# Ordering the adaLN weight loads one place earlier in a shared four-slot staging ring (two hybrid decoder layers)

### Which function is being tuned?

```python
def _mixer_layer(x, c, positions, norm_pre, norm_post, w_ada, b_ada, w_in, conv_w, gn_gain, w_out):
    mod = jax.nn.silu(c) @ w_ada + b_ada                 # (1, 3 * 2048)
    shift, scale, gate = jnp.split(mod, 3, axis=-1)
    h = _rmsnorm(x, norm_pre) * (1.0 + scale[:, None, :]) + shift[:, None, :]
    z = h @ w_in                                         # (256, 2048) @ (2048, 14336)
    gb, gcin, u, g_c, q, k, v, g_r = jnp.split(z, offs, axis=-1)
    y_conv = gb * _causal_short_conv(gcin * u, conv_w) * jax.nn.silu(g_c)
    ...                                                  # rope on q and k, retention, group norm
    y_ret = ret * jax.nn.silu(g_r)
    o = jnp.concatenate([y_conv, y_ret], axis=-1) @ w_out  # (256, 4096) @ (4096, 2048)
    return x + gate[:, None, :] * _rmsnorm(o, norm_post)

def reference(...):
    for l in range(2):                                   # DEPTH
        x = _mixer_layer(x, c, positions, ...)
    return x
```

### Which lines change?

In the list of loads, the ada or gate chunk that belongs to chunk n now stands ahead of the weight chunk n, where it stood behind it. The slot of a load is its place in the list modulo four, so slots and the tenants that a load waits for move with it. The order in which ScalarE, VectorE and TensorE do their work is as before, and so is every transfer's size.

```diff
     for n, c in enumerate(CH):
-        table.append(("w", n, 0))
         for m, at in enumerate(ADA_CHUNKS):
             if n in at:
                 table.append(("ada", m, at.index(n)))
         if c.out and c.g in GATE_CHUNKS:
             table.append(("gate", NB * c.l + c.j, GATE_CHUNKS.index(c.g)))
+        table.append(("w", n, 0))
         table += [("front", k, kc) for k, kc in front_loaded(n)]
```

### What does the profiler show before the change?

The page is one execution under the profiler, slowest core; times in us unless marked ns, Lnnn a source line. Parts: engine busy times, 40 slices in busy tenths (PEclk is TensorE's granted clock), DMA queues, the critical chain, the costliest instruction groups (busy, mean ns, idle before and its releaser), DMA issues. The chain is left out here.

```text
span 1717.7 us, 18986 instructions
## 1 busy us (share of the span) xinstructions
PE 1687.9 (98%) x7747; PEld 1379.0 (80%) x7747; DVE 1145.9 (67%) x1266; ACT 728.0 (42%) x804; POOL 51.9 (3%) x94
## 2 busy tenths in 40 slices
PE   6999999999999999999999999999999999999998
PEld 4667788888888888888888888888888888888886
DVE  2667868888678778777776455546545555577776
ACT  4444444534444444344454434344444444444342
POOL 4000000000000000000000000000000000000000
PEclk9999999999999999999999999999999999999999
DMA  9989865898798789878865666566556656678784
GB/s 341 380 301 329 291 204 175 292 301 279 242 305 292 247 300 306 309 276 280 290 196 173 201 214 196 175 207 217 186 186 206 220 185 190 207 266 294 281 286 172
DMA packets 233654, 429.25 MB, mean 250 GB/s; under 512 B 8664, under 2 KB 50024, under 8 KB 232800
## 3 DMA queue, kind: packets, MB, share of 16 engines
q1 hardware_dynamic: 225888, 408.97, 70.0%
q10 hardware_dynamic: 7680, 19.07, 4.0%
HBM read 417.57 MB, written 2.10 MB: 244 GB/s over the span
## 5 line engine op out<-in xcount | busy, mean ns | idle before, releaser
L845 DVE TENSOR_TENSOR w_lo<-stage,w_hi 128x1024 fp32r<-128x1024 f32 x574 | 697.3, 1222 | 471.7 <-ACT w_hi L632 469.0
L632 ACT CAST w_hi<-stage 128x1024 fp32r<-128x1024 f32 x574 | 601.6, 1052 | 937.8 <-PE Z L1302 810.5
L1300 PE MATMUL Z<-w_hi,H 128*128 128x512 f32 x1784 | 702.8, 394 | 5.6 <-DVE part L1045 3.8
L1302 PE MATMUL Z<-w_hi,H 128*128 128x512 f32 x1784 | 695.6, 390 | 0.0
L1301 PE MATMUL Z<-w_lo,H 128*128 128x512 f32 x1784 | 694.9, 390 | 0.0
L1300 PEld LDWEIGHTS Z<-w_hi,H 128*128 128x128 f32 x1784 | 335.1, 188 | 82.2 <-DVE part L1045 8.1
L1302 PEld LDWEIGHTS Z<-w_hi,H 128*128 128x128 f32 x1784 | 335.1, 188 | 70.9
L1301 PEld LDWEIGHTS Z<-w_lo,H 128*128 128x128 f32 x1784 | 335.4, 188 | 67.9
L866 DVE SCALAR_TENSOR_TENSOR acc<-stage,c_silu,acc 128x512 f32<-128x512 f32 x240 | 180.2, 751 | 6.8
L1300 PE MATMUL Z<-w_hi,YC 128*128 128x512 f32 x256 | 102.0, 399 | 0.0
L1300 PE MATMUL Z<-w_hi,YR 128*128 128x512 f32 x256 | 100.6, 393 | 0.0
(11 more groups left out here) (162 smaller groups left out, 727.7 us busy)
## 6 DMA issues: line engine op xcount, KB each, us to landing
stage<-in_w_in SPq DMA_DIRECT2D x186, 1024.0 KB, 5.2
stage<-in_w_ada SPq DMA_DIRECT2D x64, 1024.0 KB, 5.4
stage<-in_w_out SPq DMA_DIRECT2D x64, 1024.0 KB, 5.4
stage<-in_w_in SPq DMA_DIRECT2D x74, 512.0 KB, 4.7
front_stage<-in_w_ada SPq DMA_DIRECT2D x24, 1024.0 KB, 11.3
front_last_stage<-in_w_ada SPq DMA_DIRECT2D x8, 1024.0 KB, 12.1
behind<-R ACTq DMA_DIRECT2D x14, 448.0 KB, 3.5
taps<-in_conv_w ACTq DMA_DIRECT2D x18, 256.0 KB, 6.2
```

Of the source, the lines that this page charges most:

```text
L632: N.copy(w_bufs(n, h)[0], stage[:, slot_of(n), 2 * h:2 * h + 2, :]).then_inc(s_hi, 1)
L845: V.tensor_tensor(lo, stage[:, slot_of(n), 2 * h:2 * h + 2, :], hi.bitcast(F32), ALU.subtract)\
L1300: T.matmul(z[:, i, :], hh, wh, start=ch.first and a == 0, stop=False)
L1302: ins = T.matmul(z[:, i, :], hl, wh, start=False, stop=stop)
```

### What were the times without the change?

| what | value |
|---|---|
| measured time, median of 3 runs | 1719.67 us (1719.62 to 1719.72) |
| the profiled execution: its time, its span | 1719.67 us, 1717.7 us |
| PE busy | 1687.9 us (98%) |
| DVE busy | 1145.9 us (67%) |
| ACT busy | 728.0 us (42%) |
| DMA, mean rate | 250 GB/s |
| ACT `w_hi` casts waiting for PE | 810.5 us, 490 times |
| ACT `w_hi` casts waiting for a load of `w_in` | 97.9 us, 26 times |

### What was predicted before the run?

The prediction took TensorE to bound the kernel where the change acts, with next to nothing to gain. Some 1.5 us of gaps added to 1719.7 us gave 1721.2 us, range 1719.2 to 1728.0.

### What happened to the run time?

The edit cost 0.52% of the run time.

| | kernel before | changed kernel |
|---|---|---|
| measured time, median of 4 | 1719.64 us (1717.96 to 1719.72) | 1727.90 us (1726.98 to 1730.20) |
| ratio, 95% interval | | 1.0052 (1.0040 to 1.0064) |
| span of the profiled execution | 1717.7 us | 1727.6 us |
| DVE, ACT busy | 1145.9, 728.0 us | 1142.7, 720.5 us |

The changed kernel is 0.5% slower. It lies within the range of the prediction by a hair (1728.0) but far from its centre, and a slowdown of over 0.2% had been given less of a chance (0.35) than a difference within 0.2% (0.62).

The account below looks back on a forecast made before the run.

Parts of the forecast that it names:

- no difference of note: Whole kernel: 1719.7 + 1.5 = 1721.2 us forecast; a time within 0.2% of the kernel before had chance 0.62.
- Nothing to gain, since TensorE is busy all the time behind 200 us: TensorE behind 200 us: busy 100.00 us of 100 at full clock, so the change can only keep it fed or open gaps.
- The load four places on waits for the ada chunk's work as well, 3.11 us more: Load queue: the load four places behind waits for the ada chunk's four VectorE steps, not chunk n's subtractions, 3.11 us more.
- The ring of cast half chunks in front of TensorE absorbs 5.7 us: Before TensorE: three ready half chunks, 8.0 us, less cast and subtraction of 1.05 and about 1.25 us, leave 5.7 us.
- A cast that came 2.81 us late was absorbed in full, and such lateness adds to the new one: 2.81 + 3.11 = 5.9 us: Late load at 631 us: its 2.81 us were absorbed; with 3.11 us added, lateness is 5.9 us against 5.7 absorbable.
- Weight loads come 2.8 us late for a pair of ada chunks and about 5 us for three in a row: Neighbouring ada chunks: pairs 2.8 us late, absorbed; three in a row (60 to 62, 78 to 80) about 5 us late.
- landings of up to 9.7 us: Loads right behind an ada load in the list share the engines with it: landing takes 5.4 us, up to 9.7.
- A few gaps of under 1 us, some 1.5 us in sum: TensorE: a few gaps of under 1 us each called likely, some 1.5 us in sum.
- The strongest way to be slower: gaps of a microsecond in most of the 16 groups, 1732 us: Ada and gate groups: added lateness exceeds 5.7 us, gaps recur, about 1732 us; slower by over 0.2% had chance 0.35.

### Why was the prediction wrong, and where it was right?

The kernel became slower, 1727.90 us for 1719.64 us (ratio 1.0052, 1.0040 to 1.0064), where 1721.2 us and "no difference of note" had been called likeliest. In the profiled executions it lost 11.4 us from 133 us on and had been 1.6 us ahead there, so the distance between the two times understates the loss. The main cause of the measured outcome: weight loads that the change holds up by 3 to 6 us (those of the chunks 78, 80 and 115) are issued back to back with other large transfers, and land in 8.7 to 13.9 us instead of 5 to 5.6 us. At two places that makes a cast over 8 us late, TensorE runs dry for 2.30 us near 486 us and 2.75 us near 691 us, and its granted clock falls to the lower level behind both, 1.7 us each. With the convolution's copies (SBUF to SBUF, for its delayed tokens) cut short where the late loads meet them, and the three ada loads that go with chunks 78 to 80 put back, the kernel took 1719.5 us (ratio 1.0009, 0.9999 to 1.0018), although the other 61 loads kept the new order. The cut copies alone gave 1723.75 us.

- *Nothing to gain, since TensorE is busy all the time behind 200 us.* Right. No variant was faster than the kernel before beyond its interval.
- *The load four places on waits for the ada chunk's work as well, 3.11 us more.* Right as to what it waits for: the queue's waits for VectorE's ada and gate work, ahead of loads of the output projection, went from 61.2 to 214.8 us. But it is one of two ways. The kernel with the new slots and the old issue order took 1727.98 us, and the one with the old slots and the new issue order 1725.08 us. The second way, a weight load that is itself free to go but stands behind an ada load that is not, was not counted. Chunk 80 went out 5.62 us later than before: its slot was free 2.16 us later, and the other 3.46 us it stood behind its ada load.
- *The ring of cast half chunks in front of TensorE absorbs 5.7 us.* Right. TensorE freed the ring's places for chunks 80 and 115 at 475.39 and 679.90 us, and their casts began at 483.48 and 688.35 us, 8.1 and 8.45 us late; less 5.7 us this is 2.4 and 2.75 us, and the gaps are 2.30 and 2.75 us. It holds in other runs too: 9.9 us late and a gap of 4.16 us with the new slots alone, 6.8 us late and a gap of 1.10 us with the ada and gate loads cut to a quarter.
- *A cast that came 2.81 us late was absorbed in full, and such lateness adds to the new one: 2.81 + 3.11 = 5.9 us.* A misreading. The 2.81 us are ScalarE's idle time before that cast. Its place in the ring had been free since 629.97 us and it began at 631.14 us, so it was 1.2 us late, and the sum is 4.3 us, well inside 5.7 us.
- *Weight loads come 2.8 us late for a pair of ada chunks and about 5 us for three in a row.* This step failed. It took the wait and left the landing near its median, though it had named landings of up to 9.7 us. At the first three in a row (chunks 60 to 62) it was off by little: a cast 6.5 us late, of which 1.9 us is the longer landing of chunk 62 (7.46 us for 5.59 us), and one gap of 0.70 us. At the second three (78 to 80) the loads of the taps and of the decay table went out in the same microsecond, chunk 78 took 11.95 us to land for 4.93 us, and chunk 80 8.74 us for 5.0 us. No run moved the loads of the taps and the decay table, so their share stays open; with the ada load beside it cut to a quarter, chunk 78 still took 9.2 us. Chunk 115, which has no ada chunk of its own, went out 0.4 us behind chunk 114 and 0.7 us ahead of the copies and took 13.9 us for 5.6 us; with the copies cut short it took 10.1 us. With the ada and gate loads cut to a quarter, VectorE's work on them as it was, the kernel took 1719.97 us; with that work cut to a quarter, transfers as they were, 1718.00 us. The loss needs loads that are both late and slow to land.
- *A few gaps of under 1 us, some 1.5 us in sum.* The sum was mis-sized: 6.4 us of gaps. The fall of the clock had no term at all, 3.4 us more. The Trainium skill has this as a hazard ("TensorE: Matmul & The Clock Gate", section "HAM oscillation — how this bites in real kernels": waits for DMA between bursts of matmuls let TensorE drop back to half its clock). This case's trace agrees, with a granted clock of 0.86 and 0.83 in the stretches of 10 us at the two gaps.
- *The strongest way to be slower: gaps of a microsecond in most of the 16 groups, 1732 us.* Near in the total, wrong in the mechanism. The loss sat in four of the eight ada groups or just behind them, and in no gate group: between 700 and 860 us, in those of layer 0, the casts waited 72.5 us for loads, 6.0 us at the longest, while TensorE was busy 160.00 of 160 us. Little room was left there, as the kernels with the new order alone and with the quarter loads had gaps of 0.31 and 0.19 us in that stretch.

How the transfers share is told by the Trainium skill as well ("DMA: Bandwidth & Descriptors", section "Queues, rings and completion order"): each DMA engine takes turns between the queues that have work for it, packet by packet. By that, a load in flight slows down when another queue's copies start. The trace agrees as far as it goes: right behind chunk 114's load, the load of chunk 115 took 13.9 us with the whole copies beside it and 10.1 us with the copies cut short. The lead over the copies was short in the kernel before as well (1.1 us, for 0.7 us), where it took 5.6 us; there the load ahead of it had gone out 3.0 us earlier, not 0.4 us.

### What carries over to other kernels?

Where one in-order queue fills a ring, list the loads in the order in which their consumers give the slots back: an item that is given back late and stands early holds up both the load that takes its slot and every load behind it. Do not stop at how late a load is issued; look at what else is on the DMA engines at the new moment, and add the landing time of a load that had such company (12.48 us was to be seen in the kernel before, beside the same copies). Reckon the slack of the last ring in front of TensorE (here 5.7 us), as it told the two long gaps to 0.1 us, and count lateness from the moment at which the place in the ring is free, not from the idle time before the cast. Give the lowered clock behind a gap a term of its own (1.7 us each here, behind gaps of 2.30 and 2.75 us).

### What did the runs show of the hardware that was not expected?

- A gap as short as 1.76 us could be followed by a fall of TensorE's clock to its lower level. Behind 200 us it fell behind gaps of 2.26, 2.30, 2.60, 2.75 and 4.16 us, and not behind one of 2.65 us (at 523 us, in the kernel with the new slots and the old issue order: granted clock 1.00). Near 73 us it fell behind gaps of 1.76, 1.84 and 1.86 us (the kernel with the old slots and the new issue order, the kernel before, and the one with short copies and three loads put back), and not behind gaps of 1.70 to 1.74 us in four others. In the kernel before TensorE had been busy 10.00 us of 10 up to 70 us, and the granted clock was 0.71 from 75 to 80 us. So the length of the gap alone does not say; each fall cost about 1.7 us.
- A load of 1 MB that lands in 5.0 to 5.6 us with a few microseconds' distance to its neighbours took 13.9 us when it went out 0.4 us behind another and 16.2 us within 1 us of two others, with copies from SBUF to SBUF of 448 KB each beside it, and 10.1 us behind the one with these copies cut short.
